# The first loads and splits of a long kernel, in another order and in smaller pieces

### What is the reference?

```python
def rmsnorm(x, g):
    xf = x.astype(jnp.float32)
    y = xf * lax.rsqrt(jnp.mean(xf * xf, axis=-1, keepdims=True) + EPS)
    return (y * g.astype(jnp.float32)).astype(x.dtype)

def short_conv_mixer(xn, w_in, conv_w, conv_b, w_out):
    """y = W_out( B * conv3(C * h) * silu(z) ), causal depthwise width-3 conv."""
    bg, cg, hv, z = jnp.split(xn @ w_in, 4, axis=-1)
    u = cg * hv
    y = lax.conv_general_dilated(
        u, conv_w[:, None, :].astype(u.dtype), window_strides=(1,),
        padding=[(CONV_WIDTH - 1, 0)], dimension_numbers=("NWC", "WIO", "NWC"),
        feature_group_count=A_WIDTH) + conv_b
    return (bg * y * jax.nn.silu(z)) @ w_out
```

### What does the change do?

The two row blocks of x are loaded in column halves, first both left halves, and TensorE transposes the left half without the right. The weights of units 0 and 1 are loaded by one transfer for each k tile, and split, subtracted and waited for in quarters of two k tiles. Unit 2 goes to a third raw buffer in the arena, so that its load waits for nothing. The small parameters are loaded by ScalarE's queue, not SyncE's. VectorE sums the squares ahead of the subtraction of unit 1. GpSimd's program is the same.

```diff
+        raw_third = at("raw_third", [P, SLOT], F32, arena_at + 32 * tile_bytes)
...
+                def first_tile(u, k):
+                    return sp.dma_start(raw[u][:, 512 * k:512 * k + 512].rearrange("p (s c) -> p s c", s=4),
+                                        quad[:, k, :, P * u:P * u + P])
...
                 if u0 == 0:
-                    dst = slot(0, 8, 512)
-                    for k, signal in ((0, sem("first_half")), (4, landed[0])):
-                        for s in range(4):
-                            sp.dma_start(dst[:, k:k + 4, s * P:s * P + P], src[s][:, k:k + 4, 0:P]).then_inc(signal, 16)
-                    small_inputs(False)
-                    step(1, 1, None)
+                    for k in range(8):
+                        first_tile(0, k).then_inc(sem(f"first_in{k // 2}"), 16)
+                    sp.dma_start(cst[:, P:C_COLS], a["constants"][:, P:C_COLS]).then_inc(sem("cst_in"), 16)
+                    for k in range(8):
+                        first_tile(1, k).then_inc(sem(f"second_in{k // 2}"), 16)
+                    whole(raw_third, 2, landed[0])
+                    step(1, 3, 4)
...
-            for t in range(NT):
-                sp.dma_start(xrow[:, t, :], a["x"][0, t * P:(t + 1) * P, :]).then_inc(sem("x_in"), 16)
-            sp.dma_start(cst[:, P:C_COLS], a["constants"][:, P:C_COLS]).then_inc(sem("cst_in"), 16)
-            sp.wait_ge(sem("grow_clear"), 1)
-            small_inputs(True)
+            for half in range(2):
+                c = slice(512 * half, 512 * half + 512)
+                for t in range(NT):
+                    sp.dma_start(xrow[:, t, c], a["x"][0, t * P:(t + 1) * P, c]).then_inc(sem(f"x_in{half}"), 16)
...
ScalarE
+            act.wait_ge(sem("grow_clear"), 1)
+            small_inputs(True)
+            small_inputs(False)
+            def first_quarter(u, q):
+                c = slice(1024 * q, 1024 * q + 1024)
+                act.wait_ge(sem(f"first_in{q}" if u == 0 else f"second_in{q}"), 32)
+                A(whi[u][:, c], raw[u][:, c], ACT.Copy).then_inc(sem("first_hi") if q % 2 == 0 else hi_ready, 1)
...
-                        if m == 0 and n == 3:
-                            act.wait_ge(sem("first_half"), 64)
-                            split_half(0, 0, half_cut(0)[0])
-                if m == 0:
-                    act.wait_ge(landed[0], 64)
-                    split_half(0, *half_cut(0))
+                        if m == 0 and n % 2:
+                            first_quarter(0, n // 2)
...
             renorm(0, G_A)
-            split(1)
+            for q in range(4):
+                first_quarter(1, q)
             root(0)
             act.wait_ge(sem("angle_ready"), 2)
...
VectorE
-                    if m == 0 and c in (2, 4):
-                        split(0, (c // 4,))
+                    if m == 0 and c:
+                        first_quarter(0, c - 1)
...
             renorm(0, G_A)
-            split(1)
             token_squares(0)
+            for q in range(4):
+                first_quarter(1, q)
...
TensorE
-                    if k == 0:
+                    if u < 2 and k % 4 == 0:
+                        pe.wait_ge(sem("first_lo"), 2 * u + k // 4 + 1)
+                    if u < 2 and k % 4 == 2:
+                        pe.wait_ge(lo_ready, 2 * u + k // 4 + 1)
+                    if u >= 2 and k == 0:
                         pe.wait_ge(lo_ready, 2 * u + 1)
```

More of the change, by code:

```diff
@@ L319, in conv_layer, with whole @@
                 src = a["a_w_in"][j].rearrange("(k p) (s c) -> s p k c", p=P, s=4)
+                quad = a["a_w_in"][j].rearrange("(k p) (s c) -> p k s c", p=P, s=4)
+                def first_tile(u, k):
+                    return sp.dma_start(raw[u][:, 512 * k:512 * k + 512].rearrange("p (s c) -> p s c", s=4),
+                                        quad[:, k, :, P * u:P * u + P])
+                def whole(dst, f, signal):
+                    to = dst[:, :].rearrange("p (k c) -> p k c", k=8)
+                    for s in range(4):
+                        sp.dma_start(to[:, :, s * P:s * P + P], src[s][:, :, f * P:f * P + P]).then_inc(signal, 16)
                 def step(b, f, guard):
@@ L338, in conv_layer @@
                         step(b, b, 2 * (u0 + b) - 2)
-                with sp.Fori(1, 4) as i:
+                with sp.Fori(2 if u0 == 0 else 1, 4) as i:
                     for b in range(2):
@@ L343, in conv_layer @@
                     plain(u0 + 8 + h, a["a_w_out"][j], 4 * h, 0)
[L345 to L359, removed]
-            sp.dma_start(ident, a["constants"][:, C_ID:C_ID + P]).then_inc(sem("ident_in"), 16)
-            for t in range(NT):
-                sp.dma_start(xrow[:, t, :], a["x"][0, t * P:(t + 1) * P, :]).then_inc(sem("x_in"), 16)
-            sp.dma_start(cst[:, P:C_COLS], a["constants"][:, P:C_COLS]).then_inc(sem("cst_in"), 16)
-            sp.wait_ge(sem("grow_clear"), 1)
-            small_inputs(True)
+            sp.dma_start(ident, a["constants"][:, C_ID:C_ID + P]).then_inc(sem("ident_in"), 16)
+            for half in range(2):
+                c = slice(512 * half, 512 * half + 512)
+                for t in range(NT):
+                    sp.dma_start(xrow[:, t, c], a["x"][0, t * P:(t + 1) * P, c]).then_inc(sem(f"x_in{half}"), 16)
             conv_layer(A0, 0)
@@ L406, in _, with small_inputs, split_half @@
             A = nc.scalar.activation
-            def split_half(b, lo, hi):
-                A(whi[b][:, lo:hi], raw[b][:, lo:hi], ACT.Copy).then_inc(hi_ready, 1)
+            def small_inputs(first):
+                rows = ((G_A, "a_norm", 16), (G_CW, "a_conv_w", 48), (G_CB, "a_conv_b", 16), (G_B, "b_norm", 8),
+                        (G_C, "c_norm", 8), (G_N2, "norm_g_2", 16), (G_NF, "norm_f_2", 8),
+                        (G_QL, "c_q_lat_norm", 3), (G_KVL, "c_kv_lat_norm", 2))
+                for col, name, c in rows[:1] if first else rows[1:]:
+                    act.dma_start(grow[col:col + c, 0, :], a[name].rearrange("(n c) -> n c", c=P))\
+                        .then_inc(sem("a_norm_in" if first else "grow_in"), 16)
+                if first:
+                    return
+                others = [(grow[G_CQ:G_CQ + 1, 0, 0:96], a["c_q_norm"]), (grow[0:1, 1, 0:96], a["c_k_norm"]),
+                           (grow[17:18, 1, 0:64], a["c_k_norm"][:, 0:64]),
+                           (grow[1:17, 1, :], a["pool_scale_2"].rearrange("(n c) -> n c", c=P))]
+                for dst, src in others:
+                    act.dma_start(dst, src).then_inc(sem("grow_in"), 16)
+            act.wait_ge(sem("grow_clear"), 1)
[5 more added lines that the diff above has]
+                A(whi[u][:, c], raw[u][:, c], ACT.Copy).then_inc(sem("first_hi") if q % 2 == 0 else hi_ready, 1)
+            def split_half(b, lo, hi, third=False):
+                A(whi[b][:, lo:hi], (raw_third if third else raw[b])[:, lo:hi], ACT.Copy).then_inc(hi_ready, 1)
             def split_quarter(u, q):
                 if q == 0:
-                    act.wait_ge(landed[u % 2], 64 * (u // 2 + 1))
+                    act.wait_ge(landed[u % 2], 64 * (u // 2))
                     act.wait_ge(unit_done, u - 1)
@@ L467, in step @@
                     A(cgS, acc_tile(b, 1), ACT.Copy).then_inc(sem("cg_ready"), 1)
-                    act.wait_ge(landed[b], i * 64 + 64 * (u0 // 2 + 2))
-                    split_half(b, 0, SLOT // 2)
+                    act.wait_ge(landed[b], i * 64 + 64 * (u0 // 2 + 1))
+                    third = isinstance(u, int) and u == A0
+                    split_half(b, 0, SLOT // 2, third)
                     act.wait_ge(sem("zr_ready"), ky + j + 1)
                     A(sz, zr, ACT.Silu).then_inc(sem("sz_ready"), 1)
-                    split_half(b, SLOT // 2, SLOT)
+                    split_half(b, SLOT // 2, SLOT, third)
                     act.wait_ge(sem("y_ready"), y0 + j + 1)
@@ L776, in _, with split_half, first_quarter @@
             TT, TS, STT = V.tensor_tensor, V.tensor_scalar, V.scalar_tensor_tensor
-            def split_half(b, lo, hi):
-                TT(wlo[b][:, lo:hi], raw[b][:, lo:hi], whi[b][:, lo:hi].bitcast(F32), ALU.subtract)\
-                    .then_inc(lo_ready, 1)
+            def split_half(b, lo, hi, third=False):
+                TT(wlo[b][:, lo:hi], (raw_third if third else raw[b])[:, lo:hi], whi[b][:, lo:hi].bitcast(F32),
+                   ALU.subtract).then_inc(lo_ready, 1)
+            def first_quarter(u, q):
+                c = slice(1024 * q, 1024 * q + 1024)
+                if q % 2 == 0:
+                    dve.wait_ge(sem("first_hi"), 2 * u + q // 2 + 1)
+                else:
+                    dve.wait_ge(hi_ready, 2 * u + q // 2 + 1)
+                TT(wlo[u][:, c], raw[u][:, c], whi[u][:, c].bitcast(F32), ALU.subtract)\
+                    .then_inc(sem("first_lo") if q % 2 == 0 else lo_ready, 1)
             def split_quarter(u, q):
@@ L802, in renorm @@
             def renorm(m, gain):
```

(21 more changed lines are left out.)

### What does the profiler show before the change?

One profiled execution on the slowest core, in us unless ns is written; L12 is line 12 of the kernel. 1 busy time (PEld: TensorE's weight loads), 2 busy tenths in 40 slices (PEclk: granted clock), 3 DMA queues, 4 the chain that ended last, 5 costly groups with the idle time before them and its releaser, 6 DMA issues.

```text
span 1083.4 us, 17563 instructions
## 1 busy us (share of the span) xinstructions
PE 1013.5 (94%) x7165; PEld 935.1 (86%) x7165; DVE 649.3 (60%) x998; ACT 498.0 (46%) x666; POOL 337.4 (31%) x270
## 2 busy tenths in 40 slices
PE   4799999899989989988999999899999999999798
PEld 4799998687759989755899999899999997988698
DVE  3477756895674554458457766677655644555632
ACT  3444345446663434427354336324444336474621
POOL 7944212441110310532143333776400200132400
PEclk8999998899979999759999999999999999999998
DMA  8668445322333313423067754434664462424400
GB/s 230 152 156 232 155 148 175 129 105 78 125 109 103 98 50 97 173 61 79 6 170 184 204 174 172 160 122 164 218 235 158 169 214 92 155 79 155 156 1 39
DMA packets 127526, 148.49 MB, mean 137 GB/s; under 512 B 12595, under 2 KB 83520, under 8 KB 127456
## 3 DMA queue, kind: packets, MB, share of 16 engines
q1 hardware_dynamic: 127008, 146.39, 42.1%
q0 software_dynamic: 448, 1.12, 0.4%
HBM read 146.44 MB, written 1.05 MB: 136 GB/s over the span
## 4 chain that ended last, share of the span: by engine, by line
PE 62%; DVE 8%; ACT 5%; POOL 3%; issue 3%; DVEq 0%; ACTq 0%; POOLq 0%
PE acc L1501 38%; PE aux L1501 23%; POOL arena L1374 1%; DVE wlo L779 1%; POOL arena L1375 1%; POOL arena L1373 1%; PE aux L1798 1%; ACT whi L417 1%; ACT arena L447 1%; DVE wlo L788 1%; DVE score L1056 1%; DVE work L1098 1%; DVE top L1055 1%; DVE sqy L989 0%; DVE arena L871 0%
## 5 line engine op out<-in xcount | busy, mean ns | idle before, releaser
L779 DVE TENSOR_TENSOR wlo<-raw,whi 128x2048 fp32r<-128x2048 f32 (+4 forms) x132 | 295.2, 2264 | 145.4 <-ACT whi L409 143.6
L1501 PE MATMUL acc<-xh,whi 128*128 128x256 f32 (+1 forms) x1200 | 346.0, 288 | 12.3 <-DVE wlo L779 10.1
L1501 PE MATMUL acc<-xl,whi 128*128 128x256 f32 (+1 forms) x1200 | 342.8, 286 | 0.0
L1501 PE MATMUL acc<-xh,wlo 128*128 128x256 f32 (+1 forms) x1200 | 342.7, 286 | 0.0
L409 ACT ACTIVATE whi<-raw 128x2048 fp32r<-128x2048 f32 (+4 forms) x132 | 215.1, 1661 | 118.1 <-PE aux L1501 66.5
L1501 PEld LDWEIGHTS acc<-xh,whi 128*128 128x128 f32 (+1 forms) x1200 | 233.3, 194 | 16.5 <-DVE wlo L779 10.4
L1501 PEld LDWEIGHTS acc<-xl,whi 128*128 128x128 f32 (+1 forms) x1200 | 233.6, 195 | 0.0
L1501 PEld LDWEIGHTS acc<-xh,wlo 128*128 128x128 f32 (+1 forms) x1200 | 233.4, 194 | 0.0
L1501 PE MATMUL aux<-yh,whi 128*128 128x256 f32 x384 | 108.9, 284 | 0.0
L1501 PE MATMUL aux<-yh,wlo 128*128 128x256 f32 x384 | 108.7, 283 | 0.0
L1501 PE MATMUL aux<-yl,whi 128*128 128x256 f32 x384 | 108.7, 283 | 0.0
(11 more groups left out here) (283 smaller groups left out, 1724.8 us busy)
## 6 DMA issues: line engine op xcount, KB each, us to landing
raw<-in_a_w_in SPq DMA_DIRECT2D x60, 512.0 KB, 6.5
raw<-in_sb_w_in SPq DMA_DIRECT2D x48, 512.0 KB, 5.7
raw<-in_b_w_in SPq DMA_DIRECT2D x36, 512.0 KB, 5.2
raw<-in_pool_w_in SPq DMA_DIRECT2D x32, 512.0 KB, 5.8
raw<-in_a_w_out SPq DMA_DIRECT2D x16, 512.0 KB, 4.8
raw<-in_pool_w_out SPq DMA_DIRECT2D x16, 512.0 KB, 4.9
raw<-in_sb_w_out SPq DMA_DIRECT2D x16, 512.0 KB, 5.2
raw<-in_c_w_in SPq DMA_DIRECT2D x12, 512.0 KB, 5.4
```

Of the source, the lines that this page charges most:

```text
L779: TT(wlo[b][:, lo:hi], raw[b][:, lo:hi], whi[b][:, lo:hi].bitcast(F32), ALU.subtract)\
L1501: return nc.tensor.matmul(out_, lhsT, rhs, start=start, stop=stop, skip_group_check=True)
```

### What were the times without the change?

| what | before |
|---|---|
| median of 3 runs (lowest to highest) | 1081.18 us (1076.1 to 1084.76) |
| the profiled execution: its time, and its span | 1085.21 us, 1083.4 us |
| busy: PE, DVE, ACT, POOL | 94%, 60%, 46%, 31% of the span |
| PE's longest waits in the first 75 us: x; `wlo` of unit 0; sum of squares; `wlo` of unit 2 | 8.06, 7.00, 4.28, 3.08 us |
| granted clock of PE, 18 to 27 us; 36 to 41; 54 to 60; 60 to 110 | 0.62; 0.75; 0.72; 1.00 |
| GpSimd's busy time, 18 to 54 us | 35.0 us of 36 |

### What happened to the run time?

The kernel now needs 0.84% more time.

The changed kernel is slower: the ratio of the times is 1.0084 with a 95% interval of 1.0062 to 1.0106, so 9.1 us (6.7 to 11.4) of 1080. The medians of all 19 executions of each are 1091.84 us and 1080.17 us; the ratio is not their quotient (1.0108), and it is taken from the fast executions, without one of the changed kernel that took 1396.5 us at a mean granted clock of 0.643. The forecast was no change, within 1% and with a range to 1086 us: the change in time is within that 1%, and the median lies above the range.

The account below looks back on a forecast made before the run. The prediction took the start of unit 2, set by GpSimd's angles and ScalarE's sines, to bound the kernel. Earlier units' saving counted nothing, GpSimd -1 us: a sum of 0 to -1 us, so 1080 us, range 1073 to 1086.

Parts of the forecast that it names:

- GpSimd's program isn't touched: First layer, GpSimd's angles before unit 2: its operations stay the same and it is busy until its last angle ends at 49.94 us.
- GpSimd's move: GpSimd's angles ahead of unit 2: the one thing that can move, taken as -1 us, with 2 either way.
- VectorE's interference: GpSimd's angles: one operation took 2.20 us beside VectorE's subtractions, a like one 0.73 without; VectorE's total stays alike.
- the end follows unit 2: TensorE in the first layer: the kernel's end moves with the start of unit 2, at 55.15 us, and nothing ahead of it.
- the saving ahead of it is lost: Units 0 and 1 end some 6 to 9 us sooner, but TensorE's wait before unit 2 grows from 3.08 to about 10.
- without a hole at full clock: TensorE from unit 2 on, from 55.15 us: it runs without waits and at full clock to the end.
- the way to slower: Start of unit 2: GpSimd held up and its positions later, 4 us; TensorE's clock low longer, 3 us; ends at 1088 us.
- without pause: GpSimd before unit 2: it is busy with no gaps until its last angle ends at 49.94 us.

### Why was the prediction wrong?

- **The main cause of the loss is the place of one load.** GpSimd works out rotary angles, ScalarE's sines wait for them, and behind the sines ScalarE splits the third block of weights (unit 2), for which TensorE waits. The angles need a load of constants. The change issues this load behind the eight transfers of the first block (unit 0), at 13.07 us instead of 2.13; GpSimd's first operation moves from 9.91 to 18.62 us, its last angle from 49.94 to 56.46, and TensorE's start on unit 2 from 55.15 to 61.78. With that load alone put back the changed kernel took 1082.58 us, 1.0006 (0.9975 to 1.0037) of the time before; with that load alone moved, the kernel before took 1092.97 us, 1.0083 (1.0051 to 1.0116), as much as the loss of the whole change, 1.0084.
- **The step that failed: "GpSimd's program isn't touched", taken as if its start weren't either.** The prediction found that GpSimd sets the start of unit 2. In its sum it put GpSimd's move at -1 us, with 2 either way, for VectorE's interference alone, and took GpSimd's start (9.91 us in the profile before) as given. But GpSimd's program waits there for two inputs, the positions and the constants, and the diff shows the second one leaving its place in SyncE's order. The profile of before named the positions as what ended that wait (5.27 us), since they came last; the constants, issued at 2.13 and 7.5 us on the way, were there at about 9.6 us, hardly sooner. In the profile of the kernel before with most of the second set of angles left out, whose start is the same, they even came last:

```profile
10.18 0.40 POOL L1351 CAST arena<-table 128x256 f32<-128x256 int32 x1 [5.55 <-DMA cst<-in_constants]
```

The term, put at -1 us, was +6.5.
- **Right: the end follows unit 2, and the saving ahead of it is lost.** TensorE ends the second block of weights (unit 1) 10.5 us sooner, somewhat more than the forecast of 6 to 9, and nothing of it reaches unit 2. With the load of the constants put back TensorE waits 13.17 us ahead of unit 2 (the forecast was about 10), and the time is that of before within the interval. With most of the second set of angles left out as well, the wait is gone and the kernel takes 1067.55 us, against 1074.35 for the kernel before with the same omission; so the saving is real, and hidden by the angles.
- **Read too smoothly: that TensorE runs "without a hole at full clock" from unit 2 on.** In the profile of before the granted clock is 0.62 from 55.15 to 57 us and 0.50 from there to 59, and TensorE waits in later layers too (once 3.8 us for VectorE's `ytmp`). The changed kernel's delay is 7.73 us at the norm of the second layer and 1081.66 - 1072.54 = 9.12 at the last. One stretch of the third layer took 37.28 us in two of the six profiled executions and 41.2 in four, with the same program there. So the end follows the start of unit 2 only to within some microseconds; this wasn't what made the forecast miss.
- **Right in kind, wrong in the input: the way to slower.** It had an input of GpSimd land late by 4 us and a colder clock for 3 us. The constants, not the positions, made GpSimd 8.71 us late at the start and 6.52 at the end; the clock cost 1.24 us more than before. TensorE ran at 0.50 of the clock, the lower level of 1.2 GHz, until between 67 and 68 us, after standing idle for 20.21 us; before, after 3.08 us idle, until about 59. In four traces the time lost at low clock behind a wait of 3.08, 10.43, 13.17 and 20.21 us was 1.71, 1.90, 2.87 and 2.95 us. The two terms together, 6.63 at unit 2 and 1.24 of clock, make 7.87 of the 9.1 us; the rest is within the interval of 6.7 to 11.4.
- **VectorE's interference moved little.** From first operation to last angle GpSimd took 40.03 us before and 39.44 in the changed kernel with early constants, so the new pieces and their order moved it by 0.59, within what was forecast. (Its busy time from 18 to 54 us before is 33.2 us, not the 35.0 of the table; the gaps in the chain of angles are 0.1 us and less, so "without pause" holds.) With late constants it took 39.20 in the kernel before and 37.84 in the changed one: the late start gave back 0.8 to 1.6 us of its delay, likely because more of the chain then ran behind VectorE's subtractions. The Trainium skill, "SBUF — State Buffer", section "SBUF: two separate sides", says that VectorE and GpSimd share a pair of ports under an exclusive lock, which a VectorE operation with two SBUF inputs takes against a GpSimd operation that reads SBUF. This trace agrees. In GpSimd's timeline of the changed kernel two like operations stand close together, the first, of 2.33 us, beside VectorE's subtraction of 59.32 to 61.73 us, the second, of 0.28 us, behind it (a copy of GpSimd's that began at 59.37 us still took only 0.22):

```profile
59.55 2.33 POOL L1435 TENSOR_SCALAR idx_tab<-trig 128x32 f32<-128x32 f32 x1
...
61.99 0.28 POOL L1435 TENSOR_SCALAR idx_tab<-trig 128x32 f32<-128x32 f32 x1
```

### What carries over to other kernels?

When a diff moves a load, look up every engine that waits for it, also those whose program isn't touched: an engine's start is a part of its chain. A small load that the longest chain needs goes ahead of large ones, even though it holds these up (here by about a microsecond: with the constants early unit 0 starts at 15.94 us, not 14.65). A wait's releaser in the profile is only the input that came last; ask when the others came, and what happens if one of them moves. And before work ahead of a join is made faster, find the arm that arrives last there: here 10.5 us of saving ended in TensorE's wait for the angles.

### What did the runs show of the hardware?

Issuing transfers took SyncE time of its own: the eight of 256 KB took 9.94 us, 1.24 each, where the constants took 0.43 at the start of the kernel before and 0.82 behind the eight; what makes the eight slow to issue wasn't tried. So in one queue the place in the program's order was worth 10.9 us (2.13 to 13.07), while issue to landing took 7.5 us before and 5.4 after. The parameter loads cost their issuer time too: before, SyncE spent 13.31 to 17.94 us on twelve of them between units 0 and 1; now ScalarE spends 1.08 to 8.50 us on all thirteen, and unit 1's first transfer is issued at 13.94 us instead of 17.94. ScalarE's first table load moved by this from 0.74 to 8.53 us, and its first operation on x follows it at 9.82 us without idle time. The Trainium skill, "DMA: Bandwidth & Descriptors", section "Issuing engines are not separate DMA queues", says that starting transfers from several engines saves only the issuing engine's own time. These issue times agree as far as they go; whether the transfers themselves became faster wasn't measured by itself.
